# A two-layer pooling and gating trunk on eight cores: x in the weights' queue, and a mixer's tables loaded later

**Trace summary.** One profiled execution on the slowest core, in us unless ns is written; L12 is line 12 of the kernel. 1 busy time (PEld: TensorE's weight loads), 2 busy tenths in 40 slices (PEclk: granted clock), 3 DMA queues, 4 the chain that ended last, 5 costly groups with the idle time before them and its releaser, 6 DMA issues.

```text
span 1300.5 us, 21745 instructions; the slowest of 8 cores (1296.9 to 1300.5 us)
## 1 busy us (share of the span) xinstructions
PE 1236.8 (95%) x7481; PEld 662.0 (51%) x7481; DVE 769.9 (59%) x1478; ACT 584.7 (45%) x1088; POOL 134.0 (10%) x164
## 2 busy tenths in 40 slices
PE   3299999999999999999999999999999999999995
PEld 0156565555555555545444555554555555454543
DVE  4287856545454554568777768754545455454577
ACT  5349443333333333367534665433333333333474
POOL 0000000000000000055220230000000000000060
PEclk9599999999999999999999999999999999999998
DMA  9989936524342433311100025521303031100025
GB/s 256 200 140 172 160 62 114 98 41 92 64 92 46 91 66 66 66 33 34 33 1 1 1 55 100 106 40 27 65 1 66 1 66 33 34 1 1 1 86 191
DMA packets 23881, 91.08 MB, mean 70 GB/s; under 512 B 2768, under 2 KB 10192, under 8 KB 15696
## 3 DMA queue, kind: packets, MB, share of 16 engines
q0 software_dynamic: 9392, 67.34, 29.2%
q1 hardware_dynamic: 14384, 22.35, 5.6%
HBM read 145.43 MB, written 11.01 MB: 120 GB/s over the span
## 4 chain that ended last, share of the span: by engine, by line
PE 87%; DMA 5%; DVE 3%; ACT 2%; issue 2%; POOL 1%; SPq 0%; DVEq 0%; ACTq 0%; POOLq 0%
PE ps L1032 35%; PE ps L1006 34%; PE ps L1272 5%; PE ps L1185 4%; PE ps L1155 3%; DMA ring<-w_pack 2%; PE ps L848 2%; DMA xT_sb<-x_pack 2%; ACT hT_sb L708 1%; DMA arena<-wsp_pack 1%; PE ps L587 1%; PE ps L642 1%; PE ps L1187 1%; DVE xT_sb L1311 1%; DVE hT_sb L711 1%
## 5 line engine op out<-in xcount | busy, mean ns | idle before, releaser
L745 DVE SCALAR_TENSOR_TENSOR xT_sb<-ps,modT,xT_sb 128x512 f32<-128x512 f32 (+3 forms) x728 | 459.1, 637 | 432.4 <-PE ps L1032 386.5
L1032 PE MATMUL ps<-arena,ring 128*128 128x384 bf16 (+3 forms) x2624 | 521.9, 343 | 1.0 <-DVE arena L755 0.9
L1006 PE MATMUL ps<-hT_sb,ring 128*128 128x384 bf16 (+2 forms) x2592 | 519.7, 345 | 0.0
L1012 ACT ACTIVATE arena<-ps 128x384 bf16<-128x384 f32 (+3 forms) x324 | 169.8, 528 | 498.9 <-PE ps L1006 498.8
L1032 PEld LDWEIGHTS ps<-arena,ring 128*128 128x128 bf16 x2624 | 253.9, 98 | 217.3 <-issue 2.2
L1006 PEld LDWEIGHTS ps<-hT_sb,ring 128*128 128x128 bf16 x2592 | 251.1, 98 | 216.3 <-issue 0.2
L1014 ACT ACTIVATE arena<-arena 128x384 bf16<-128x384 bf16 (+3 forms) x324 | 180.6, 561 | 26.9
L562 POOL DMA_DIRECT2D ring<-w_pack x62 | 33.2, 536 | 843.1 <-PE ps L587 307.6
L634 POOL TENSOR_TENSOR sq<-sq 128x512 f32<-128x512 f32 (+3 forms) x77 | 88.8, 1153 | 181.0 <-ACT sq L630 175.0
L630 ACT ACTIVATE sq<-xT_sb 128x512 f32<-128x512 f32 (+1 forms) x88 | 50.2, 578 | 46.7 <-DVE xT_sb L745 30.9
L639 ACT ACTIVATE sq<-xT_sb 128x384 bf16<-128x384 f32 (+3 forms) x128 | 55.3, 496 | 25.7 <-DMA xT_sb<-x_pack 12.0
(11 more groups left out here) (102 smaller groups left out, 541.4 us busy)
## 6 DMA issues: line engine op xcount, KB each, us to landing
ring<-w_pack POOLq DMA_DIRECT2D x62, 1024.0 KB, 9.3
xT_sb<-x_pack SPq DMA_DIRECT2D x3, 1536.0 KB, 25.5
xT_sb<-x_pack SPq DMA_DIRECT2D x2, 2048.0 KB, 18.8
y_pack<-xT_sb SPq DMA_DIRECT2D x8, 512.0 KB, 2.8
y_pack<-xT_sb SPq DMA_DIRECT2D x8, 384.0 KB, 2.8
ring<-w_pool POOLq DMA_DIRECT2D x1, 1024.0 KB, 24.2
y_pack<-xT_sb SPq DMA_DIRECT2D x4, 256.0 KB, 3.0
arena<-sp_pack POOLq DMA_DIRECT2D x1, 736.0 KB, 25.2
```

Source lines behind the costliest of these rows:

```text
L745: nodes.append(S.op("dve", lambda e: e.scalar_tensor_tensor(out=xs, in0=P_(v)[:, 0:n], scalar=mcol(l, vG, dco), in1=xs, op0=ALU.mult, op1= ...
L1006: mms = [(lambda e, dc=dc: e.matmul(P_(v)[:, 0:n], pv(key, 512)[:, dc, fc * 128:(fc + 1) * 128], hT.ap()[:, dc, c0:c0 + n], start=(dc == 0 ...
L1012: ev = S.op("act", lambda e: e.activation(out=av, in_=P_(v)[:, 0:n], func=AF.Relu), reads=[(v.key, 0, 1)], writes=ak, cost=c_act(n), vbs=[v])
L1032: mms.append((lambda e, fc=fc, av=av: e.matmul(P_(v)[:, 0:w], pv(key, 1024)[:, fc, dco * 128:(dco + 1) * 128], av, start=(fc == 0), stop=( ...
```

**Starting point.**

- time, median of 3 runs: 1302.1 us (1301.3 to 1302.87)
- the profiled execution's own time: 1302.05 us
- its span on the slowest core (core 3): 1300.5 us
- spans of the eight cores: 1296.9 to 1300.5 us
- PE busy: 1236.8 us (95%)
- DVE busy: 769.9 us (59%)
- ACT busy: 584.7 us (45%)
- weight pieces, software queue: 67.34 MB
- x, small inputs and outputs, hardware queue: 22.35 MB

**Computes.**

```python
def trunk(x, c, ...):                       # 2 layers, D_MODEL 1024, D_FF 4096
    for i in range(2):
        sh1, sc1, g1, sh2, sc2, g2 = split(silu(c) @ w_ada[i] + b_ada[i])
        h = rms_norm(x, norm_g[i, 0]) * (1 + sc1) + sh1
        y = pool_mixer(h) if i == 0 else sgu_mixer(h)
        x = x + g1 * y
        h = rms_norm(x, norm_g[i, 1]) * (1 + sc2) + sh2
        x = x + g2 * (relu(h @ w1[i]) ** 2 @ w2[i])
    return rms_norm(x, final_g)
# pool_mixer: four channel groups; mean over the last 2, 4, 8, 16 tokens minus the token,
#   a 256 x 256 matrix per group, and a scale per channel
# sgu_mixer: u, v = split(gelu(h @ w_in + b_in)); v = layer_norm(v);
#   (u * (tril(w_sp) @ v + b_sp)) @ w_out, w_sp 128 x 128 per head group, in chunks of 128 tokens
```

**Modification.** Every group of x is issued from GpSimd's queue, between the weight pieces: groups 0 and 1 first, group 2 ahead of the piece `("ada", 0, 8)`, groups 3 and 4 ahead of `("ada", 0, 10)`. Some pieces change places. The priorities (`S.base`) of the first stage are rewritten, and `pool_z` and `pool_P` go together as `zp`; the second norm's affine is split between ACT and DVE for each group. A node can carry an `earliest` model time, which `sgu_setup`, the loading and preparation of the gating mixer's tables, uses. One scratch of `sample_pool` moves.

```diff
-DMA_RATE = 300.0e3
+DMA_RATE = 315.0e3
 PIECES = [("ada", 0, a) for a in (2, 3)] + [("wpool", 0, 0)] + [("ada", 0, a) for a in (4, 5, 8, 9, 6, 7)] \
-    + [("w1", 0, 0), ("ada", 0, 10), ("ada", 0, 11), ("w2", 0, 0), ("ada", 0, 0), ("ada", 0, 1)]
-for _b in range(1, 8):
+    + [("w1", 0, 0), ("ada", 0, 10), ("ada", 0, 11), ("w2", 0, 0), ("w1", 0, 1), ("ada", 0, 0), ("ada", 0, 1), ("w2", 0, 1),
+       ("ada", 1, 0), ("ada", 1, 1)]
+for _b in range(2, 8):
...
-                    u.start = ready(u)
+                    u.start = max(u.earliest, ready(u))
...
-    def load_x(g, after=()):
+    def load_x(g):
         t0, n = GR[g]
-        S.op("sp", lambda e: e.dma_start(
+        queue(S.op("pool", lambda e: e.dma_start(
...
-    for g in range(3):
-        load_x(g)
+    load_x(0)
+    load_x(1)
...
-    GATE = {("ada", 0, 2): 2, ("ada", 0, 8): 4}
+    XBEFORE = {("ada", 0, 8): (2,), ("ada", 0, 10): (3, 4)}
...
+        for g in XBEFORE.get(key, ()):
+            load_x(g)
...
+        keep, S.base = S.base, (-1.0 if l == 0 else S.base)   # ada_piece: its DVE operations
...
+    S.base = -5.0
+    load_upto(("ada", 0, 10))
+    S.base = 18.0
     for a in (2, 3):
-        S.base = 34.0
         ada_piece(0, a)
-    load_upto(("ada", 0, 5))
-    S.base = -5.0
-    load_x(3, after=[prev[0]])
-    load_x(4, after=[prev[0]])
-    for g in range(5):
-        S.base = [5.0, 12.0, 20.0, 53.0, 62.0][g]
+    def zp(g):
+        S.base = [5.0, 12.0, 50.0, 86.0, 91.0][g]
         pool_z(g)
-    S.base = 14.0
-    pool_P(0)
-    S.base = 25.0
-    pool_P(1)
+        S.base = [14.0, 20.0, 54.0, 90.0, 95.0][g]
+        pool_P(g)
...
-    for a in (4, 5):
-        S.base = 50.0
-        ada_piece(0, a)
-    for a in (8, 9, 6, 7):
-        S.base = 70.0
+    for a, b in ((4, 32.0), (5, 36.0), (8, 57.0), (9, 63.0), (6, 70.0), (7, 77.0)):
+        S.base = b
         ada_piece(0, a)
...
-        affine(0, 1, hb(g), n, "act" if g < 3 else "dve")
+        affine(0, 1, hb(g), n, "mix")
-    cl = [51.0, 60.0, 70.0, 80.0, 90.0]
+    cl = [43.0, 51.0, 61.0, 94.0, 99.0]
...
+    zp(1)
+    pm(0)          # pm(g): pool_mm(g) and h2_prompt(g)
+    zp(2)
+    pm(1)
+    pm(2)
+    zp(3)
+    zp(4)
+    pm(3)
+    pm(4)
...
-        S.base = 120.0
+        S.base = 130.0
+        load_upto(("ada", 0, 1))
...
+        S.earliest = 300.0     # sgu_setup: its four loads
...
+        S.earliest = 400.0     # sgu_setup: wsp and bias
...
-    S.base = 108.0
+    S.base = 98.0
     ada_piece(0, 10)
     ada_piece(0, 11)
     S.base = None
-    S.clk = 93.0
+    S.clk = 82.0
     mlp(0, after=lambda g: norm(1, 0, g), hooks=hooks0, first=sample_pool)
```

More of the change, by code:

```diff
@@ L65 @@
     __slots__ = ("eng", "subs", "deps", "cost", "prio", "stream", "vbs", "idx", "table", "after", "nbytes", "evac",
-                 "start", "fin", "done", "left", "users", "pos", "snap", "sig", "sigval", "swaits", "glue")
+                 "earliest", "start", "fin", "done", "left", "users", "pos", "snap", "sig", "sigval", "swaits", "glue")
     def __init__(self, eng, cost, prio, stream, idx):
@@ L80, in __init__ @@
         self.evac = []
+        self.earliest = 0.0
         self.glue = None
@@ L140, in op @@
         n.nbytes = nbytes
+        n.earliest = self.earliest
         n.after = list(after)
@@ L296, in emit_all @@
         for n in self.nodes:
-            n.start = 0.0
+            n.start = n.earliest
         self.schedule()
@@ L522, in build_program, with queue @@
     xoff = [8 * t0 for (t0, n) in GR]
-    def load_x(g, after=()):
+    prev = [None]
+    def queue(node):
+        prev[0] = node
+    def load_x(g):
         t0, n = GR[g]
-        S.op("sp", lambda e: e.dma_start(
+        queue(S.op("pool", lambda e: e.dma_start(
             out=xT.ap()[:, :, t0:t0 + n], in_=d_xp.ap()[:, 8 * t0:8 * t0 + 8 * n].rearrange("p (c t) -> p c t", t=n)),
-            writes=XK(t0, t0 + n), stream="s_x%d" % g, cost=0.1, nbytes=4096 * n, after=after)
-    for g in range(3):
-        load_x(g)
+            writes=XK(t0, t0 + n), stream="s_x%d" % g, cost=0.53, nbytes=4096 * n, after=[prev[0]] if prev[0] is not None else []))
+    S.base = -5.0
+    load_x(0)
+    load_x(1)
     S.op("act", lambda e: e.activation(out=siluT.ap(), in_=vcol(VCT, 136).rearrange("p (a b) -> p a b", b=NSEQ), func=AF.Silu),
@@ L543, in build_program @@
     piece_vb = {}
-    prev = [None]
     S.base = -5.0
-    GATE = {("ada", 0, 2): 2, ("ada", 0, 8): 4}
+    XBEFORE = {("ada", 0, 8): (2,), ("ada", 0, 10): (3, 4)}
     def load_piece(i):
@@ L562, in load_piece @@
             n = S.op("pool", lambda e, v=v, i=i: e.dma_start(out=ring[v.slot].ap(), in_=d_wpk.ap()[i]),
-                     reads=gate, writes=[(v.key, 0, 1)], stream="w%d" % i, cost=0.53, vbs=[v], nbytes=1 << 21,
+                     writes=[(v.key, 0, 1)], stream="w%d" % i, cost=0.53, vbs=[v], nbytes=1 << 21,
                      after=[prev[0]] if prev[0] is not None else [])
@@ L605, in ada_piece @@
                  reads=[MK(l, vi, dc0, 4)] + VR, writes=[MK(l, vi, dc0, 4)], cost=0.3)
+        S.base = keep
     sqi = [0]
@@ L853, in pool_mm @@
                 S.evac(ch, nd)
+    S.base = -5.0
+    load_upto(("ada", 0, 10))
+    S.base = 18.0
     for a in (2, 3):
-        S.base = 34.0
         ada_piece(0, a)
-    load_upto(("ada", 0, 5))
-    S.base = -5.0
-    load_x(3, after=[prev[0]])
-    load_x(4, after=[prev[0]])
-    for g in range(5):
-        S.base = [5.0, 12.0, 20.0, 53.0, 62.0][g]
-        pool_z(g)
-    S.base = 14.0
-    pool_P(0)
-    S.base = 25.0
-    pool_P(1)
-    S.base = 26.0
+    def zp(g):
+        S.base = [5.0, 12.0, 50.0, 86.0, 91.0][g]
+        pool_z(g)
+        S.base = [14.0, 20.0, 54.0, 90.0, 95.0][g]
+        pool_P(g)
+    zp(0)
+    S.base = 22.0
     wpv = piece_vb[("wpool", 0, 0)]
@@ L894, in h2_prompt, with pm @@
         z_ops(hb(g), t0, n, R, RK)
-        affine(0, 1, hb(g), n, "act" if g < 3 else "dve")
-    cl = [51.0, 60.0, 70.0, 80.0, 90.0]
-    for g in range(5):
+        affine(0, 1, hb(g), n, "mix")
+    cl = [43.0, 51.0, 61.0, 94.0, 99.0]
+    def pm(g):
         S.base = cl[g]
@@ L901, in build_program @@
         h2_prompt(g, cl[g] + 3.0)
-        if g + 2 < 5:
-            S.base = cl[g] + 4.0
-            pool_P(g + 2)
+    zp(1)
[7 more added lines that the diff above has]
+    pm(4)
     def sample_pool():
@@ L974, in sample_pool @@
             ch = S.chain(mms, v)
-            tk = [AR(H3 + hf * 2048, H3 + hf * 2048 + 2048)]
-            t4 = arF(H3 + hf * 2048, 512).rearrange("p (c b t) -> p c b t", c=4, t=8)
-            t3 = arF(H3 + hf * 2048, 512).rearrange("p (c t) -> p c t", t=128)
+            tk = [AR(HH + hf * 2048, HH + hf * 2048 + 2048)]
+            t4 = arF(HH + hf * 2048, 512).rearrange("p (c b t) -> p c b t", c=4, t=8)
+            t3 = arF(HH + hf * 2048, 512).rearrange("p (c t) -> p c t", t=128)
             ev = S.op("dve", lambda e, v=v, t4=t4, hf=hf: e.tensor_tensor(
@@ L1142, in sgu_setup @@
             S.evac(ch, ev)
+        S.earliest = 0.0
     def u_part(g):
```

**Outcome.** The edit hardly moved the run time (-0.38%).

| | before | after |
|---|---|---|
| time, median of 6 runs each on one chip | 1302.48 us | 1297.53 us |
| ratio, 95% interval | | 0.9962 (0.9951 to 0.9973) |
| the profiled execution's own time | 1302.05 us | 1297.52 us |
| its span, slowest core | 1300.5 us (core 3) | 1295.9 us (core 5) |
| spans of the eight cores | 1296.9 to 1300.5 us | 1293.8 to 1295.9 us |

The change makes the kernel 0.38% faster, some 5 us.

What follows compares the result with a forecast made beforehand. The prediction took late supply before TensorE's dense pooling matmuls as the bound. A start 18 us earlier, less 4.1 (square sums) and 2.5 (stalls), plus 1 (late tables), saved about 12.5 us: 1289.5 us, range 1283 to 1299.

Steps and rivals of the forecast that it cites:

- A start that is earlier by some microseconds shortens the span by as much, if data keep up.: TensorE's dense pooling start: busy practically all the time from 60 us, so 18 us earlier shortens the span by as much.
- x groups 0 and 1 take 14 us, until about 17 us.: Opening x transfer: only groups 0 and 1 (3.67 MB) precede the weights, 14 us instead of 22.0 us for three groups.
- w_pool is there at 33 us, and its scaling and 2.2 us more set the start at 41.5 us.: Before the pooling: w_pool lands at about 33 us, ScalarE scales it, pooling starts at about 41.5 us instead of 59.4.
- The square sums of group 2 come back as 4.1 us.: TensorE's dense part: square sums of x group 2, which filled idle time before, now add 4.1 us.
- 2 to 3 us of stalls from groups 3 and 4 of x.: First MLP: groups 3 and 4 land at about 89 us, their VectorE work meets the residual adds, 2 to 3 us stalls.
- The late tables give below 1 us.: Gating mixer: late tables remove one VectorE wait of 4.5 us, of which TensorE felt below 1 us.
- The strongest way to a slower time: the order reaches group 3's sums before its x, or the second MLP weight is late.: TensorE's fixed order: each wait 10 us or more, about 1307 us; slower by over 0.2% had chance 0.08.

**Why the prediction was right about the side and wrong about the size.**

Main cause: TensorE's dense part (pooling, then the MLP) starts 12.3 us earlier, at 46.9 us instead of 59.2, because the conditioning piece that it waits for lands at 44.9 instead of 58.2 us: three groups of x no longer travel ahead of it or beside it. But the span gets only 4.6 us shorter, because on the slowest core the first MLP weight doesn't land before 90.1 us, and the first MLP matmul starts 0.13 us behind it. In four kernels in the new order the span ended 1205.5 to 1206.4 us behind that matmul, whether the dense part had started at 46.9 or at 53.8 us.

Of the 12.3 us, 4.2 us became new idle time of TensorE, 3.3 us of it ahead of that matmul. Another 3.5 us became busy time of TensorE. The square sums of x group 2 (sums over channels for the norm), which used to fall into the idle start, are 1.7 us of it. About 2 us are the MLP's first product, whose first sixteen matmuls ran at half clock behind the wait (4.42 us; 2.76 us on a core at full clock).

The late tables of the gating mixer are a condition of the gain: with them early, the new order took 1316.7 us.

Two runs show that the weight alone is enough to hold that matmul; VectorE's chain in front of it merely ended at the same time. With VectorE's work cut by some 4 us, all eight cores waited 0.7 to 3.9 us for that weight and the MLP started no earlier; the kernel took 1297.7 us. With groups 3 and 4 of x sent ahead of it (and group 2 at the front), it landed at 99.7 us and the kernel took 1308.1 us.

Step by step, what was predicted and what was found:

- "A start that is earlier by some microseconds shortens the span by as much, if data keep up." This is the step that failed: the data didn't keep up, and the landing of the first MLP weight was never priced. From the landing of x group 1 at 21.4 us to that of the weight at 90.1 us the queue brought 22.0 MB (read), one transfer behind the other, and the transfer engines were full. TensorE had 39.7 us of work between the start of the pooling and the MLP, so by our estimate (90.1 - 39.7) a dense start before about 50 us earns nothing; the start that was forecast, 41.5 us, would have brought no more than the measured one.
- "x groups 0 and 1 take 14 us, until about 17 us." Mis-sized. Group 1 landed at 21.4 us (issued at 2.7 us, 18.7 us to landing), and the next piece at 28.6 us. The rate of the start of the kernel before, 262 GB/s, was not reached: the profile moved 153 GB/s in the first 10 us, the small inputs of SyncE's queue among it. The three pieces behind it are 4.5 to 5.2 us late.
- "w_pool is there at 33 us, and its scaling and 2.2 us more set the start at 41.5 us." The wrong gate. `w_pool` took 33.3 us from its issue at 4.6 us, so it landed at 37.9 us. But the pooling stands in TensorE's order behind the third conditioning piece in both kernels, and the 2.2 us of the kernel before were a wait for it. In the changed kernel the scaled matrices also waited for a ring buffer, until that piece was used: six pieces had been issued at once. The scaling began at 46.3 us, ran beside the pooling, and cost TensorE 0.9 us. These two steps make 46.9 us out of 41.5.
- "The square sums of group 2 come back as 4.1 us." Mis-sized. In the idle start the eight sums took 4.1 us because they kept step with the squarings on ScalarE that feed them (4.3 us for eight). Inside the dense part eight such sums take 1.7 us. That TensorE's busy time behind the start grew by 3.5 us, near the forecast, is luck: most of the rest is the half clock behind the wait, which the sum didn't have. The rows of the kernel before:

```profile
24.71 4.27 ACT L639 ACTIVATE sq<-xT_sb 128x512 bf16<-128x512 f32 x8 [0.41 <-DMA xT_sb<-x_pack]
25.49 4.12 PE L642 MATMUL ps<-sq,ones 128*128 128x512 bf16 x8 [2.69 <-ACT sq L639]
```

And eight such sums in the chain of waits of the changed kernel (start, us):

```profile
68.27 1.74 PE ps L652 x8
```

- "2 to 3 us of stalls from groups 3 and 4 of x." Short, and the wrong cause: 4.2 us, mostly ahead of the first MLP matmul. VectorE was full from 72 to 92 us there, with work on groups 1 and 2, and the weight was no earlier. Groups 3 and 4 came soon enough (94.8 and 100.2 us): no engine waited for them.
- "The late tables give below 1 us." For the old order nearly right: alone they gave 0.1%, 1.5 us between medians. What was missed is that they are a condition of the rest. With the new order and the tables early, the kernel took 1316.7 us: on the slowest core VectorE waited 20.5 us for one table, TensorE 18.0 us. The trace before showed the hint, a wait of 4.5 us on one core and 1.2 us on another; what a fixed order makes of such a wait was not asked.
- "The strongest way to a slower time: the order reaches group 3's sums before its x, or the second MLP weight is late." Neither happened. It was the first MLP weight that came late, in the changed kernel by 3 us or less, and by 5 us when groups 3 and 4 were sent earlier.

In terms of the sum: 18 - 4.1 - 2.5 + 1, about 12.5 us, was forecast; 12.3 - 1.7 - 2 - 4.2, about 4.4 us, is what the terms measured.

The order of a queue explains why the changed start was possible. In the kernel before, SyncE issued groups 3 and 4 of x already at 13.6 us, ahead of the first weight piece at 25.2 us; their place behind a weight piece held only in the scheduler's model. Group 4 was in flight beside the weights in GpSimd's queue until 66.3 us, and the third conditioning piece came 31.3 us after its issue. In one queue, the same 3.1 MB issued behind that piece left it at 50.4 us, even a little earlier than 51.8 us without them. The Trainium skill ("DMA: Bandwidth & Descriptors", section "Queues, rings and completion order") says that a transfer engine goes round between the queues that have work, packet by packet; the two traces agree, though the kernel with the same order in two queues and the new priorities wasn't run.

None of these orders improved the steady rate of the weights. Two pieces in a row landed 6.1 us apart, each 2.1 MB read and 1.05 MB written, or 345 GB/s read; over the whole stretch from 21.4 to 90.1 us it was 321 GB/s. The Trainium skill ("DMA: Bandwidth & Descriptors", section "Specifications") gives about 358 GB/s as the limit of HBM for one core; the trace lies 4% below it for the two pieces and 10% below it for the stretch.

What stays open: what the kernel would take if the first MLP weight came earlier in the queue, which no run tried. VectorE was full until 92 us, and on the changed kernel's slowest core its chain ended within 0.1 us of the weight, so we'd expect little there from an earlier weight alone. Nor was the new order of x separated from the new priorities.

**What to carry to other kernels.**

Before pricing an earlier start, find the instruction that stands ahead of it in the engine's fixed order, and price its landing; then ask when the next needed piece lands at the rate that the transfers already have, since an engine that starts 12 us earlier against the same supply can end up waiting for it: here 4.6 of the 12.3 us were left. Work that filled an idle start is priced at what it takes at the new place, not at the pace of the engine that fed it in the old one (1.7 us, not 4.1). A small transfer whose consumer stands in the order of a shared engine is a risk of its own full latency on the worst of eight cores: move the consumer far behind the transfer, even where the average trace shows nearly no wait. When two edits go together, price them as a pair: here one was worth 0.1% alone and 1.3% beside the other.

**What the runs showed of the hardware.**

- With the gating mixer's tables early in the new order, a 0.5 MB table issued beside full weight traffic took 8.0 us on one core and 20.7 us on another in the same execution; a 0.5 MB output took 18.5 and 24.4 us. The same table in the kernel before took 13.1 us.
- A gap of 2.5 us on TensorE, with thin 17-column matmuls ahead of it, was followed by half clock (1.2 instead of 2.4 GHz): the granted clock was 1.00 until 90 us, 0.50 from 92 to 94 us and 1.00 again from 96 us. On another core of the same execution no half clock followed a gap of 2.35 us at the same place. Windows of 2 us of the changed kernel:

```profile
core 5: us, PE busy (x) PEld busy (x) DVE busy (x) ACT busy (x) POOL busy (x), PEclk, DMA share, GB/s
88.00:90.00 2.00, 0.00 (x0) 0.00 (x0) 2.00 (x7) 1.97 (x4) 0.53 (x1) 1.00 1.00 321
90.00:92.00 2.00, 1.76 (x9) 1.00 (x10) 2.00 (x4) 2.00 (x5) 0.00 (x0) 0.79 1.01 344
92.00:94.00 2.00, 2.00 (x8) 0.93 (x7) 0.87 (x2) 2.00 (x5) 0.00 (x0) 0.50 1.02 352
...
96.00:98.00 2.00, 2.00 (x13) 1.18 (x12) 0.00 (x0) 1.53 (x4) 0.00 (x0) 1.00 1.06 197
```

A busy TensorE at half clock is still counted as busy, so such a stretch hides in the busy time.
